# Broadcasting the delta rule's gate rows with TensorE and ScalarE instead of two DMAs

## The diff under test

The store of `gbt` and the per-head DMAs are gone. In their place, for each head, TensorE does four fp32 products (8 partitions deep, 264 columns each): a column of the identity, broadcast to 128 columns, picks the row of the head and lays it on all partitions of a PSUM bank. They take the four `chain` banks, and ScalarE copies each to `gB` or `r3` (4 copies of 128x264). `bcast` counts 1.8 in the table WORK instead of 0, and the positions of many steps change. In the rounds of all heads but the last, `pair` moves from 1.5 to 1, `bcast` from 66 to 72, `decay` from 73 to 72.5, `s4` from 52.07 to 48.07, and `l2k` from tile 39 to tile 42.

```diff
@@ -61,39 +61,38 @@
 
 
 
-PREPARE = ((1.5, "pair"), (6, "turn"), (9, "x1"), (13, "u1"), (18, "x2"), (23, "u2"),
+PREPARE = ((1, "pair"), (6, "turn"), (9, "x1"), (13, "u1"), (18, "x2"), (23, "u2"),
            (28, "x3"), (33, "u3"), (38, "x4"), (43, "u4"), (48, "x5"), (53, "u5"),
            (59, "x6"), (65, "u6"))
-DECAYS = ((66, "bcast"), (73, "decay"))
+DECAYS = ((72, "bcast"), (72.5, "decay"))
 SCAN = ((0.52, "v0"), (5.18, "s0"), (8.86, "k1"), (11.5, "v1"), (15.15, "s1"), (18.33, "k2"),
         (22.47, "v2"), (27.63, "s2"), (30.3, "k3"), (33.44, "v3"), (37.1, "s3"), (38.28, "k4"),
-        (46.41, "v4"), (52.07, "s4"), (53.4, "nsq"), (56.65, "norm"), (68.5, "gain0"), (69.6, "gain1"),
+        (46.41, "v4"), (48.07, "s4"), (53.4, "nsq"), (56.65, "norm"), (68.5, "gain0"), (69.6, "gain1"),
         (70.5, "parts"), (74.5, "hiz"))
-LAST_SCAN = ((0, "v0"), (6.02, "s0"), (6.52, "k1"), (6.52, "v1"), (6.71, "s1"), (10.88, "k2"),
-             (13.58, "v2"), (17.99, "s2"), (21.23, "k3"), (22.82, "v3"), (23.7, "s3"), (29.7, "k4"),
-             (33.71, "v4"), (36.84, "s4"), (40.32, "nsq"), (42.43, "norm"), (50.14, "gain0"), (50.86, "gain1"),
-             (51.45, "parts"), (51.97, "hiz"))
+LAST_SCAN = ((0, "v0"), (6.52, "s0"), (6.52, "k1"), (6.52, "v1"), (6.71, "s1"), (10.88, "k2"),
+             (13.58, "v2"), (17.99, "s2"), (19.73, "k3"), (22.82, "v3"), (23.7, "s3"), (23.7, "k4"),
+             (28.71, "v4"), (30.84, "s4"), (34.32, "nsq"), (36.43, "norm"), (44.14, "gain0"), (44.86, "gain1"),
+             (45.45, "parts"), (45.97, "hiz"))
 
 L2NORM = ((19.5, "siluqk"), (21, "siluz"), (23, "l2q"), (23, "lnq"), (27, "stq0"), (27, "stq1"),
-          (27, "stq2"), (39, "l2k"), (42, "lnk"), (48, "stk0"), (48, "stk1"), (48, "stk2"),
+          (27, "stq2"), (42, "l2k"), (42, "lnk"), (48, "stk0"), (48, "stk1"), (48, "stk2"),
           (48, "siluv"))
 L2_FIRST = ((21.01, "siluz"), (22.55, "siluqk"), (25.3, "l2q"), (25.3, "lnq"), (27.1, "stq0"), (30.4, "stq1"),
-            (30.4, "stq2"), (37, "l2k"), (40, "lnk"), (45.3, "stk0"), (45.9, "stk1"), (50, "stk2"),
-            (59.1, "siluv"))
-L2_LAST = ((18.91, "siluz"), (21.38, "siluqk"), (22.99, "l2q"), (22.99, "lnq"), (25.08, "stq0"), (26.13, "stq1"),
+            (30.4, "stq2"), (37, "l2k"), (37, "lnk"), (40.3, "stk0"), (41.4, "stk1"), (42.5, "stk2"),
+            (54.6, "siluv"))
+L2_LAST = ((18.91, "siluz"), (20.38, "siluqk"), (22.99, "l2q"), (22.99, "lnq"), (25.08, "stq0"), (26.13, "stq1"),
            (27.17, "stq2"), (30.21, "l2k"), (30.21, "lnk"), (30.21, "stk0"), (33.44, "stk1"), (34.48, "stk2"),
-           (42.3, "siluv"))
-
-FIRST_HEAD = ((9.9, "siluqk"), (13.95, "l2q"), (14.04, "lnq"), (18, "stq0"), (18.45, "stq1"), (18.45, "stq2"),
-              (19.34, "l2k"), (19.43, "lnk"), (22.85, "stk0"), (23.75, "stk1"), (24.65, "stk2"), (25.55, "siluv"))
-SECOND_HEAD = ((46.2, "siluqk"), (48.4, "l2q"), (48.4, "lnq"), (56.9, "stq0"), (58, "stq1"), (58.7, "stq2"),
-               (65.7, "l2k"), (65.81, "lnk"), (70.1, "stk0"), (71.8, "stk1"), (81.4, "stk2"), (81.4, "siluv"))
-FIRST_STEPS = ((4.95, "gates"), (13.2, "columns"))
-FIRST_PREPARE = ((14.85, "bcast"), (25.47, "decay"), (29.7, "pair"), (30.96, "turn"), (33.93, "x1"), (42.9, "u1"),
-                 (42.9, "x2"), (43.34, "u2"), (46.8, "x3"), (50.76, "u3"), (54.23, "x4"), (57.69, "u4"),
-                 (59.36, "x5"), (62.33, "u5"), (65.3, "x6"), (68.27, "u6"))
-FIRST_DECAYS = ((62.6, "bcast1"), (72.15, "decay1"))
-WORK = {"bcast": 0, "pair": 2.3, "turn": 0.6, "x": 1.4, "u": 1.9, "k": 0.5, "v": 0.5, "s": 1.4, "nsq": 0, "norm": 1.8,
+           (41.8, "siluv"))
+
+FIRST_HEAD = ((11, "siluqk"), (15.5, "l2q"), (15.6, "lnq"), (20, "stq0"), (20.5, "stq1"), (21.5, "stq2"),
+              (22.6, "l2k"), (22.7, "lnk"), (26.5, "stk0"), (27.5, "stk1"), (28.5, "stk2"), (29.5, "siluv"))
+SECOND_HEAD = ((46.2, "siluqk"), (48.4, "l2q"), (48.51, "lnq"), (52.9, "stq0"), (54, "stq1"), (54.7, "stq2"),
+               (61.7, "l2k"), (61.81, "lnk"), (66.1, "stk0"), (67.8, "stk1"), (74.4, "stk2"), (74.4, "siluv"))
+FIRST_STEPS = ((9.85, "gates"), (18.4, "columns"))
+FIRST_PREPARE = ((14.7, "bcast"), (28.3, "decay"), (33, "pair"), (34.4, "turn"), (37.7, "x1"), (41, "u1"),
+                 (44.3, "x2"), (48.15, "u2"), (52, "x3"), (56.4, "u3"), (60.25, "x4"), (64.1, "u4"),
+                 (65.95, "x5"), (69.25, "u5"), (72.55, "x6"), (75.85, "u6"), (75.85, "bcast1"), (75.85, "decay1"))
+WORK = {"bcast": 1.8, "pair": 2.3, "turn": 0.6, "x": 1.4, "u": 1.9, "k": 0.5, "v": 0.5, "s": 1.4, "nsq": 0, "norm": 1.8,
         "l2q": 0.9, "l2k": 0.9, "columns": 0.6}
 
 
@@ -158,7 +157,7 @@
     first = products("w_proj", [7 - 5 + j for j in range(3)] + [7 + j for j in range(4)] + [5, 6])
     steps = [(at, s, 0) for at, s in FIRST_STEPS]
     steps += [(at, s, -2) for at, s in FIRST_HEAD] + [(at, s, -1) for at, s in SECOND_HEAD]
-    steps += [(at, s.rstrip("1") if s[0] in "bd" else s, int(s in ("bcast1", "decay1"))) for at, s in FIRST_PREPARE + FIRST_DECAYS]
+    steps += [(at, s.rstrip("1") if s[0] in "bd" else s, int(s in ("bcast1", "decay1"))) for at, s in FIRST_PREPARE]
     out = products("w_proj", [1]) + timed(steps, first)
     for i in range(NH + 1):
         steps = []
@@ -510,8 +509,8 @@
         self.l2_sq, self.l2_mm, self.l2_ln, self.l2_v, self.l2_exp, self.l2 = (
             new("l2_sq"), new("l2_mm"), new("l2_ln"), new("l2_v"), new("l2_exp"), new("l2"))
 
-        self.g_out, self.p_gb, self.p_dt, self.p_exp, self.p_incl, self.p_gl, self.p_lt = (
-            new("g_out"), new("p_gb"), new("p_dt"), new("p_exp"), new("p_incl"), new("p_gl"), new("p_lt"))
+        self.p_bc, self.p_gb, self.p_dt, self.p_exp, self.p_incl, self.p_gl, self.p_lt = (
+            new("p_bc"), new("p_gb"), new("p_dt"), new("p_exp"), new("p_incl"), new("p_gl"), new("p_lt"))
         self.p_pair, self.p_u, self.p_turn, self.p_ut, self.p_level = (
             new("p_pair"), new("p_u"), new("p_turn"), new("p_ut"), new("p_level"))
         self.p_x, self.p_xc, self.p_um, self.p_us = new("p_x"), new("p_xc"), new("p_um"), new("p_us")
@@ -904,6 +903,9 @@
         name, h = ev
         if name == "columns":
             chain.use(ev, s.gate_col, 6)
+        elif name == "bcast":
+            for i in range(4):
+                chain.use((name, h, i), s.p_gb, 4 * h + i + 1)
         elif name == "pair":
             for i, v in enumerate((1, 4, 5, 8)):
                 chain.use((name, h, i), s.p_u, 8 * h + v)
@@ -1280,6 +1282,14 @@
             ins = e.transpose(bank[0:n, 40 * c:40 * c + 40], t.gbt[0:40, c * P:c * P + n], cs("ident", 40, 40))
         w.then_inc(ins, s.gate_turn)
 
+    def bcast(h):
+        w.wait_ge(s.dg_dve, 10)
+        w.wait_ge(s.dg_act, 1)
+        for i, (r, (c0, n)) in enumerate(((0, COLS2[0]), (0, COLS2[1]), (32, COLS2[0]), (32, COLS2[1]))):
+            bank = ps[:, bank_of(("bcast", h, i)), :]
+            pick = cs("ident")[r:r + 8, r + h:r + h + 1].broadcast_to([8, P])
+            w.then_inc(e.matmul(bank[:, 0:n], pick, t.gbt[r:r + 8, c0:c0 + n], start=True, stop=True), s.p_bc)
+
     def pairs(h):
         qf, kf = (t.QK[h % 3][:, i, :] for i in range(2))
         w.wait_ge(s.l2, 2 * h + 2)
@@ -1431,6 +1441,8 @@
         name, h = ev
         if name == "columns":
             columns()
+        elif name == "bcast":
+            bcast(h)
         elif name == "pair":
             pairs(h)
         elif name == "turn":
@@ -1546,7 +1558,7 @@
 
 
 
-def scalar(e, s, t, B, ps, ins, x_spill, h_spill, r_spill, g_spill):
+def scalar(e, s, t, B, ps, ins, x_spill, h_spill, r_spill):
     w = Line(e)
     sm, cs = t.sm, t.cs
     split = [0]
@@ -1871,15 +1883,14 @@
         w.wait_ge(s.p_kg, h)
         w.wait_ge(s.p_qg, h)
         w.wait_ge(s.p_lt, 2 * h)
-        w.wait_ge(s.p_gl, h)
-        w.wait_ge(s.g_out, 16)
-        for dst, row in ((t.gB, h), (t.r[3], 32 + h)):
-            e.dma_start(dst[:], g_spill[row:row + 1, :].broadcast_to([P, T2])).then_inc(s.p_gb, 16)
+        for i, dst in enumerate((t.gB, t.gB, t.r[3], t.r[3])):
+            c0, n = COLS2[i % 2]
+            w.wait_ge(s.p_bc, 4 * h + i + 1)
+            w.copy(dst[:, c0:c0 + n], ps[:, B.of["bcast", h, i][0], 0:n], s.p_gb)
 
     def decay(h):
 
         w.wait_ge(s.gate_col, 6)
-        w.wait_ge(s.p_gb, 32 * (h + 1))
         w.wait_ge(s.p_u, 8 * h)
         w.wait_ge(s.p_vs, max(5 * (h - 1) + 1, 0))
         for c, n in enumerate(SIZES):
@@ -1999,11 +2010,7 @@
                 ended = ("branch", "w_bdn", 2 * ev[1] + ev[2] // 4)
             continue
         name, h = ev[0:2]
-        if name == "columns":
-            w.wait_ge(s.dg_dve, 10)
-            w.wait_ge(s.dg_act, 1)
-            e.dma_start(g_spill, t.gbt[0:40, :]).then_inc(s.g_out, 16)
-        elif name == "bcast":
+        if name == "bcast":
             bcast(h)
         elif name == "decay":
             decay(h)
@@ -2906,7 +2913,7 @@
 
     def decay(h):
         for i, (c0, n, C) in enumerate(WIDE):
```

(5 more changed lines are left out.)

## The program it belongs to

```python
g = jnp.cumsum(to_chunks(g), axis=-1)
decay = jnp.exp(jnp.where(incl, g[..., :, None] - g[..., None, :], -jnp.inf))
kb = k * beta[..., None]
lower = jnp.where(strict, jnp.einsum('nbhid,nbhjd->nbhij', kb, k) * decay, 0.0)
sol = lax.linalg.triangular_solve(eye + lower, rhs, left_side=True, lower=True)
attn = jnp.einsum('nbhid,nbhjd->nbhij', q, k) * decay
q_dec = q * jnp.exp(g)[..., None]
```

## The kernel as it stood

| what | value |
|---|---|
| time, median of 3 | 2965.21 us (2964.75 to 2965.72) |
| profiled execution: time / span | 2965.21 us / 2963.4 us |
| TensorE (PE) busy | 2839.8 us, 96% |
| VectorE (DVE) busy | 1454.5 us, 49% |
| ScalarE (ACT) busy | 1136.2 us, 38% |
| GpSimd (POOL) busy | 516.1 us, 17% |
| granted TensorE clock, mean | 0.983 of full speed |
| chain that ended last, by engine | PE 85%, ACT 8%, DVE 4%, DMA 1% |

### Profiler output for the unedited kernel

The page is one execution under the profiler, slowest core; times in us unless marked ns, Lnnn a source line. Parts: engine busy times, 40 slices in busy tenths (PEclk is TensorE's granted clock), DMA queues, the critical chain, the costliest instruction groups (busy, mean ns, idle before and its releaser), DMA issues.

```text
span 2963.4 us, 37147 instructions
## 1 busy us (share of the span) xinstructions
PE 2839.8 (96%) x14525; PEld 2258.8 (76%) x14525; DVE 1454.5 (49%) x2043; ACT 1136.2 (38%) x1691; POOL 516.1 (17%) x299
## 2 busy tenths in 40 slices
PE   7999999988999999999899999998989999999999
PEld 3888888845556588887798888887867776788887
DVE  5633433355446633336654655554246664654443
ACT  3311212223444332223655555553375553432221
POOL 0000000013110100002443444433422122200000
PEclk9999999999999999999999999999999999999999
DMA  5422222142102432232211211111211111332232
GB/s 215 140 78 86 84 74 92 52 157 79 36 29 72 175 95 93 93 96 96 77 51 43 65 58 58 51 51 43 72 50 51 50 58 56 131 95 93 93 100 78
DMA packets 69728, 241.78 MB, mean 82 GB/s; under 512 B 8074, under 2 KB 8202, under 8 KB 69170
## 3 DMA queue, kind: packets, MB, share of 16 engines
q1 hardware_dynamic: 61888, 221.28, 23.1%
q10 hardware_dynamic: 7666, 18.13, 1.8%
HBM read 232.74 MB, written 6.64 MB: 81 GB/s over the span
## 4 chain that ended last, share of the span: by engine, by line
PE 85%; ACT 8%; DVE 4%; DMA 1%; issue 1%; POOL 0%; ACTq 0%; DVEq 0%; SPq 0%; POOLq 0%
PE ps L1039 59%; PE ps L1069 3%; PE ps L1418 3%; PE ps L1220 2%; ACT w_hi L433 2%; PE ps L1189 2%; PE ps L1315 2%; PE ps L1355 2%; PE ps L1512 1%; PE ps L1207 1%; PE ps L1347 1%; PE ps L1242 1%; ACT r L433 1%; PE ps L1489 1%; PE ps L1391 1%
## 5 line engine op out<-in xcount | busy, mean ns | idle before, releaser
L1039 PE MATMUL ps<-Nh,w_hi 128*128 128x512 f32 (+1 forms) x1808 | 662.3, 366 | 14.7 <-DVE Nl L440 6.2
L1039 PE MATMUL ps<-Nl,w_hi 128*128 128x512 f32 (+1 forms) x1808 | 633.5, 350 | 0.0
L1039 PE MATMUL ps<-Nh,w_lo 128*128 128x512 f32 (+1 forms) x1808 | 631.0, 349 | 0.0
L433 ACT ACTIVATE w_hi<-w_raw 128x1024 fp32r<-128x1024 f32 (+1 forms) x352 | 368.1, 1046 | 607.3 <-PE ps L1039 535.7
L440 POOL TENSOR_TENSOR w_lo<-w_raw,w_hi 128x1024 fp32r<-128x1024 f32 x127 | 310.9, 2448 | 815.0 <-ACT w_hi L433 810.5
L440 DVE TENSOR_TENSOR w_lo<-w_raw,w_hi 128x1024 fp32r<-128x1024 f32 (+1 forms) x225 | 276.3, 1228 | 280.1 <-ACT w_hi L433 270.8
L1039 PEld LDWEIGHTS ps<-Nh,w_hi 128*128 128x128 f32 x1808 | 345.2, 191 | 78.2 <-issue 28.7
L1039 PEld LDWEIGHTS ps<-Nl,w_hi 128*128 128x128 f32 x1808 | 345.7, 191 | 47.5 <-issue 2.6
L1039 PEld LDWEIGHTS ps<-Nh,w_lo 128*128 128x128 f32 x1808 | 345.6, 191 | 44.4
L1039 PE MATMUL ps<-x1h,w_hi 128*128 128x512 f32 (+1 forms) x784 | 273.9, 349 | 9.1 <-ACT x1h L433 5.4
L1039 PE MATMUL ps<-x1l,w_hi 128*128 128x512 f32 (+1 forms) x784 | 267.3, 341 | 0.0
(11 more groups left out here) (336 smaller groups left out, 4756.9 us busy)
## 6 DMA issues: line engine op xcount, KB each, us to landing
w_raw<-in_w_in SPq DMA_DIRECT2D x132, 512.0 KB, 3.5
w_raw<-in_w_proj SPq DMA_DIRECT2D x89, 512.0 KB, 3.5
w_raw<-in_w_ada SPq DMA_DIRECT2D x44, 512.0 KB, 3.6
w_raw<-in_w_out SPq DMA_DIRECT2D x48, 448.0 KB, 3.3
w_raw<-in_w_out SPq DMA_DIRECT2D x24, 512.0 KB, 3.5
w_raw<-in_w_mix_in SPq DMA_DIRECT2D x19, 512.0 KB, 3.5
w_late<-in_w_ada SPq DMA_DIRECT2D x4, 2048.0 KB, 16.8
w_raw<-in_w_bdn SPq DMA_DIRECT2D x16, 512.0 KB, 3.5
```

Of the source, the lines that this page charges most:

```text
L433: self.then_inc(self.e.activation(out, in_, func, **kw), sem)
L1039: ins = e.matmul(out[:, 512 * j:512 * j + n], a[:, kk, :], x[:, kk, c0:c0 + n], start=k == 0 and p == 0, stop=k == nt - 1 and p == 2)
```

## A guess before measuring

The prediction took TensorE as the limit in the delta stage, busy 67.9 of 70 us. Products 7, pair's wait for V 7 and l2k 6, less 5 saved at the first head, gave +15 us: about 2980 us, range 2969 to 2993.

## On the chip

| | before | changed |
|---|---|---|
| time, median | 2964.98 us (2961.78 to 2965.72, 4 runs) | 2987.83 us (2983.97 to 2989.41, 4 runs) |
| profiled execution: time / span | 2965.21 / 2963.4 us | 2990.59 / 2988.8 us |
| TensorE busy | 2839.8 us | 2854.7 us |
| ScalarE busy | 1136.2 us | 1153.8 us |

The account below looks back on a forecast made before the run.

Parts of the forecast that it names:

- The removed DMAs free nothing: Delta stage: no wait of TensorE leads to the broadcast DMAs, so removing them was to free nothing there.
- The products cost 0.9 us a head, 7 us: TensorE, delta stage: four added fp32 products of 264 columns, about 0.9 us for each of 8 heads, 7 us in all.
- The copies put off V by up to 2 us, and pair, moved nearer to v0, waits 1 us more a head, 7 us: ScalarE's added copies delay the copy of V up to 2 us; pair's wait grows about 1 us a head, 7 us.
- l2k will wait for the banks that bcast holds, 6 us: l2k, now after bcast, wants two of its four banks and can wait for ScalarE's copies: near 1 us a head, 6 us.
- The later first head saves 5 us of the turn's wait: First head's steps placed later: 5 of the 7.0 us its turn waits saved; earlier gates-to-bcast distance may take back 1 or 2.

## Review

### Why the prediction was right in direction and range, and what in its sum was off

The change replaced two DMAs per head by four products on TensorE and four copies on ScalarE, and moved many steps of the schedule. It made the kernel 23 us slower (2964.98 to 2987.83 us, ratio 1.0078). **The larger part is the new order of steps, and nearly all of the added waiting is its work.** With the DMA broadcast kept and only the order changed, the kernel took 2978.19 us, 13 us over before (9 to 18 us by its interval); with only the broadcast changed it took 2970.54 us, 5.6 us over by the median and 9 us by the ratio (5 to 13). In time alone the intervals overlap; it is the waits that tell the two apart. In the delta stage, TensorE's waits grew from 38.5 to 53.2 us with the whole change, to 53.1 us with the order alone and to 39.5 us with the broadcast alone. The waits that grew are those at `pair`, the products of a head's keys and queries, which mostly wait for a PSUM bank until ScalarE has copied V out of it: 18.7 us before, 33.6 us with the whole change.

The forecast was 2980 us, slower, in a range of 2969 to 2993 us. Its direction and range held, and its sum of +15 us was 8 us short. By its steps:

- *The removed DMAs free nothing.* Right: no wait of TensorE led to them. The shares of DMA time fell (0.18 to 0.16 in the stage), and no time came of it.
- *The products cost 0.9 us a head, 7 us.* Slightly low. In the changed kernel they take 1.10 us from their start to that of the next product, 8.8 us for 8 heads (1.22 us a head in the old order). The forecast took a row of four records for four products; an fp32 product leaves two records, so that row, 1.05 us long, held two products. The error is small by luck, as the products are cheaper than those of the row: eight records of the products 8 partitions deep took 1.17 us, and four records of the products 128 partitions deep 1.13 us, so each shallow product took about half the time of a deep one. Its records begin in pairs, 0.01 us apart, and those of the deep products one by one. Why they do was not tested. The weight loads show no such gain: 184 ns for 8x128, 190 ns for 128x128. The Trainium skill, TensorE: Matmul & The Clock Gate, section "Step-by-step: what each phase is for", says that the load's time goes with the columns and not the rows; with that, the trace agrees.
- *The copies put off V by up to 2 us, and pair, moved nearer to v0, waits 1 us more a head, 7 us.* The place was right, and the size was half of it: the waits of `pair` grew by 15 us, from 18.7 to 33.6 us. The copies are not needed for that: with no copies and no products, the new order alone brought these waits to 37.3 us. In the old order the copies ran where ScalarE had been idle for 3.41 us, and all waits of `pair` together stayed (18.7 to 18.6 us). In the new order they do run in a stretch without a gap: from the start of its copy of a projection result (`craw`) to the end of its copy of V, ScalarE took 19.3 us before and 21.4 us now. In the steady heads that does not lengthen the wait: with `pair` one tile further back it was 1.77 us again, as before, so TensorE reached it later by as much. By head, against the order alone, the broadcast made `pair` wait 1 us longer in three heads, 1 us less in four and 2.6 us less in one. What grew the waits in total is the order. Moving `pair` by one tile is worth 0.7 us in each of seven rounds: put back in the changed kernel, it cut the waits by 5.1 us; moved alone in the kernel before, it added 5.1 us of waits and 5.9 us of time (ratio 1.0019, 1.0009 to 1.0029). A tile of 0.74 us behind which a wait ends is simply the length by which the wait shrinks. So the moved `pair` is a third of the 15 us. About 3 us more come from moved norm steps (below) and 3.3 us are new in the first head; which steps cause the rest was not isolated.
- *l2k will wait for the banks that bcast holds, 6 us.* Wrong. It waited for those copies once, 2.6 us, in the first head, where it had waited 2.1 us for another copy before; in the steady rounds the copies followed the products soon enough. The step assumed that ScalarE's lag behind TensorE would reach the broadcast's banks.
- *The later first head saves 5 us of the turn's wait.* That wait did fall by 4.9 us (7.3 to 2.4 us), but most of it came back: 3.3 us of new wait at the same head's `pair`, and 0.5 us more at the norm's product. About 1 us was saved. The forecast had counted one wait and not the next one behind it. These 4 us too many and the 6 us of the step above nearly cancel, which is luck too.
- *Not in the forecast:* the earlier norm steps of the first full round. They stand on VectorE ahead of the gains, ScalarE waits 5.41 us for those (2.73 us before), and `pair` waits 8.9 us for V in the next round where before it waited 4.1 us in all. With these steps put back, ScalarE's wait was 2.72 us again, that of `pair` became 5.8 us and the time fell by 6 us, though the intervals overlap.

Products and waits do not simply add, because the clock moves too. In the kernel before, the steady rounds ran at 0.98 of full clock, with the new broadcast in the old order at 1.00, and the round stayed 85 us long though 1.2 us of products had come in. In the changed kernel two steady rounds with the clock at 0.98 took 88.0 us and one at 1.00 took 86.5 us, with the same waits of `pair`. Executions of one and the same kernel differ in this as well: with the new broadcast in the old order, three of ten took 2980 to 2983 us at a mean clock of 0.982, and seven 2968 to 2971 us at 0.984 to 0.986. So a gap of a few us between medians is not to be read as work.

### What to carry to other kernels

Where an in-order engine feeds a rotating buffer, and the step that needs a bank again already waits for it, the distance to the step that took the bank is worth its full length in time: count it in tiles before adding or moving steps, and look for the wait that stands next behind the one you remove. When a change brings both a mechanism and a new schedule, run each alone; here the schedule brought 14.6 us of new waits and the mechanism 1.0 us. The copies cost no wait where they ran in a gap: read the idle time before the place where they are to go.

### What the runs showed of the hardware

TensorE's clock can fall while the engine is never idle. With the products of the broadcast, 8 partitions deep, made twice (sixteen records in a row), the clock fell from 1.00 to 0.62 in a window in which the engine was busy for 9.00 of 9.00 us, and the kernel took 3004.66 us, 34 us above the one with single products, of which 14 us are the second set's own length at full clock (8 times 1.75 us). The engine had done 2 us of these products, and had not been idle, when the clock fell. With single products in the same place it stayed at 1.00 in the steady rounds. It fell once more in each of these rounds, behind the wait of 1.8 us of `pair`, and that too it did not do with single products. The Trainium skill, TensorE: Matmul & The Clock Gate, section "What's actually happening", has the clock set by how busy the engine has been recently; the two levels agree with this trace, but "busy" as the profile counts it does not suffice here, and the measurement decides. Whether it is the small number of rows is open: products of full depth were not tried in the same place.

Four fp32 products 8 partitions deep (264 columns each, in two groups of partitions, 0 to 7 and 32 to 39) took as long as two of full depth: 1.17 us for eight records against 1.13 us for four.
